# TensorE's program for eight experts without a loop, and the last one-hot turned inside the seventh expert

**Profile.** One profiled execution on the slowest core, in us unless ns is written; L12 is line 12 of the kernel. 1 busy time (PEld: TensorE's weight loads), 2 busy tenths in 40 slices (PEclk: granted clock), 3 DMA queues, 4 the chain that ended last, 5 costly groups with the idle time before them and its releaser, 6 DMA issues.

```text
span 1350.3 us, 18234 instructions
## 1 busy us (share of the span) xinstructions
PE 1291.9 (96%) x6606; PEld 1068.4 (79%) x6606; DVE 1107.3 (82%) x1032; ACT 963.2 (71%) x946; POOL 52.2 (4%) x74
## 2 busy tenths in 40 slices
PE   9999999999999999999899999989999979999985
PEld 8988888889988788777688877778877758887764
DVE  5647555566577999999888999978899987899997
ACT  6645544445675777898677799867789967778974
POOL 1200000000000110000000000000000000000200
PEclk9999999999999999999899999989999989999998
DMA  9925555544317999999999999999999999999980
GB/s 363 386 78 206 209 189 190 189 161 163 116 62 300 416 411 415 404 422 422 403 422 422 394 421 421 403 421 407 382 382 407 422 405 400 382 375 367 421 371 33
DMA packets 65186, 444.24 MB, mean 329 GB/s; under 512 B 7816, under 2 KB 8224, under 8 KB 13648
## 3 DMA queue, kind: packets, MB, share of 16 engines
q1 hardware_dynamic: 60336, 425.99, 79.2%
q0 software_dynamic: 4624, 17.03, 3.4%
q10 hardware_dynamic: 144, 0.07, 0.0%
HBM read 430.46 MB, written 12.59 MB: 328 GB/s over the span
## 4 chain that ended last, share of the span: by engine, by line
PE 66%; DVE 19%; issue 8%; ACT 4%; DMA 1%; SPq 0%; DVEq 0%; ACTq 0%
PE ps L591 16%; PE ps L593 15%; PE ps L592 15%; DVE wlo L1600 14%; PE ps L655 6%; PE ps L656 3%; PE ps L1169 3%; PE ps L1164 2%; PE ps L1105 2%; ACT whi L1538 1%; ACT whi L1209 1%; DMA raw<-w_dense 1%; PE ps L1045 1%; ACT raw L1265 1%; PE ps L808 1%
## 5 line engine op out<-in xcount | busy, mean ns | idle before, releaser
L1600 DVE TENSOR_TENSOR wlo<-raw,whi 128x2048 fp32r<-128x2048 f32 x395 | 894.6, 2287 | 144.3 <-ACT whi L1209 143.2
L1209 ACT ACTIVATE whi<-raw 128x2048 fp32r<-128x2048 f32 x232 | 444.3, 1916 | 152.9 <-PE ps L593 146.0
L1538 ACT ACTIVATE whi<-raw 128x2048 fp32r<-128x2048 f32 x164 | 306.1, 1909 | 18.4 <-PE ps L1164 16.0
L591 PE MATMUL ps<-whi,xt 128*128 128x512 f32 (+1 forms) x616 | 245.2, 398 | 11.0 <-DVE wlo L1600 9.5
L593 PE MATMUL ps<-whi,xt 128*128 128x512 f32 (+1 forms) x616 | 240.7, 391 | 0.0
L592 PE MATMUL ps<-wlo,xt 128*128 128x512 f32 (+1 forms) x616 | 240.7, 391 | 0.0
L591 PEld LDWEIGHTS ps<-whi,xt 128*128 128x128 f32 x616 | 117.3, 190 | 36.4 <-DVE wlo L1600 11.2
L593 PEld LDWEIGHTS ps<-whi,xt 128*128 128x128 f32 x616 | 117.2, 190 | 24.7
L592 PEld LDWEIGHTS ps<-wlo,xt 128*128 128x128 f32 x616 | 117.6, 191 | 22.9
L1169 PE MATMUL ps<-wlo,xt 128*128 128x512 f32 x448 | 125.1, 401 | 10.1 <-DVE wlo L1600 7.6
L655 PE MATMUL ps<-xt,whi 128*128 128x512 f32 x352 | 124.7, 399 | 0.0
(11 more groups left out here) (305 smaller groups left out, 1415.1 us busy)
## 6 DMA issues: line engine op xcount, KB each, us to landing
raw<-w_moe SPq DMA_DIRECT2D x336, 1024.0 KB, 15.0
raw<-w_dense SPq DMA_DIRECT2D x61, 1024.0 KB, 4.8
x_slots<-hth POOLq DMA_DIRECT2D x16, 256.0 KB, 12.6
raw<-vec_rows POOLq DMA_DIRECT2D x4, 1024.0 KB, 7.0
y_rows<-work SPq DMA_DIRECT2D x8, 512.0 KB, 12.2
raw<-w_dense SPq DMA_DIRECT2D x4, 512.0 KB, 6.9
biasb<-x_slots POOLq DMA_DIRECT2D x12, 128.0 KB, 7.1
x<-x_in SPq DMA_DIRECT2D x2, 512.0 KB, 5.3
```

The source lines that it names most:

```text
L591: mm(o, lh, rh, start=start, stop=False)
L1209: A(unit(whi, j), raw[:, slot * UNIT:(slot + 1) * UNIT], ACT.Copy).then_inc(hi_rdy, 1)
L1538: A(unit(whi, j), raw[:, s * UNIT:(s + 1) * UNIT], ACT.Copy).then_inc(hi_rdy, 1)
L1600: dve.tensor_tensor(unit(wlo, j), raw[:, slot * UNIT:(slot + 1) * UNIT], unit(whi, j).bitcast(F32), ALU.subtract).then_inc(lo_rdy, 1)
```

**Timings so far.**

- time, median of 3 runs (lowest to highest): 1363.86 us (1363.31 to 1364.35)
- the profiled execution's own time: 1352.12 us
- its span, first to last instruction: 1350.3 us
- TensorE matmuls busy: 1291.9 us (96%)
- VectorE busy: 1107.3 us (82%)
- ScalarE busy: 963.2 us (71%)
- DMA, 657 to 870 us: 416 GB/s, share 1.01
- mean granted TensorE clock: 0.990

**Reference program.**

```python
def swiglu(x, w_gate, w_up, w_down):
    return jnp.dot(jax.nn.silu(jnp.dot(x, w_gate)) * jnp.dot(x, w_up), w_down)

def moe_swiglu(x, w_router, w_gate, w_up, w_down):
    logits = jnp.dot(xt, w_router).astype(jnp.float32)
    top_logit, top_e = lax.top_k(logits, TOP_K)
    gate = jax.nn.softmax(top_logit, axis=-1)
...
    def expert_block(args):
        xb, e = args
        return swiglu(xb, w_gate[e], w_up[e], w_down[e])
...
    out = jax.ops.segment_sum(y_rows, row_tok, num_segments=n_tok)
```

**Patch.** TensorE's loop over the pairs becomes a Python loop, so its program holds four pairs one after the other, with constants in the waits. The wait for the last one-hot and its two transposes move from ahead of expert 6 to behind unit 3 of it. The programs of the other engines stay as they are; ScalarE's and VectorE's own loops remain.

```diff
-            def expert(e, again=False):
+            def expert(e, again=False, before_last=False):
...
                     r.then_inc(w_used, 1)
+                    if j == 3 and before_last:
+                        pe.wait_ge(oh_rdy, 2)
+                        turn_onehot()
                     if j == 1 and again:
                         scatter(e, 0)
...
             first_gather()
-            with pe.Fori(0, PAIRS - 1) as n:
-                expert(n * 2)
-                small_expert(n * 2 + 1, n)
-            pe.wait_ge(oh_rdy, 2)
-            turn_onehot()
-            expert(N_EXP - 2)
-            small_expert(N_EXP - 1, PAIRS - 1, True)
+            for n in range(PAIRS):
+                expert(n * 2, before_last=n == PAIRS - 1)
+                small_expert(n * 2 + 1, n, n == PAIRS - 1)
             scatter_last(N_EXP, 1)
```

**Estimate beforehand.** The prediction took TensorE to set the pace in the experts. Gains of 4.3 us each at experts 2 and 4 and 7.5 at expert 6, together 16 us, less about one, gave 1349 us, range 1344.5 to 1357.

**Outcome.** Faster: a run takes 1.3% less time than it did.

| | before | after |
|---|---|---|
| time, median of 4 runs (lowest to highest) | 1363.74 us (1363.31 to 1364.35) | 1346.13 us (1345.58 to 1347.44) |
| ratio, 95% interval | | 0.9872 [0.9855, 0.9889] |
| the profiled execution's own time | 1352.12 us | 1345.68 us |
| its span | 1350.3 us | 1343.9 us |

The change makes the kernel 17.6 us faster. The two traces differ by 6.4 us only, for the profiled execution of before was of another kind than its timed runs. Executions of one and the same kernel come in two lengths some 13 us apart, by whether VectorE waits in expert 7 for the rows that GpSimd's indirect DMAs pick. The timed runs of both kernels in the table are all of the long kind, the profiled execution of before is of the short kind, and that of after of the long.

The account below looks back on a forecast made before the run.

Parts of the forecast that it names:

- TensorE sets the pace: In the experts, an even expert's unit takes TensorE 2.8 us, more than VectorE's 2.29 us for a low part.
- The pause at experts 2 and 4 is the return of the loop: Where experts 2 and 4 start, 3.7 us between half-ready gathered rows and first matmul are the loop's branch and body fetch.
- The one-hot need not be turned ahead of expert 6: At expert 6, units 0 and 1 run during the one-hot wait; 8.0 us less 0.5 for transposes gives 7.5 us.
- Size of a loop return: At experts 2 and 4, 3.7 + 1.4 us, less about 0.8 for low-part waits, gives 4.3 us each.
- the half clock behind the pause: After each pause the first seven matmuls take 3.14 us instead of 1.7; a shorter pause should save 1.4 us.
- the shorter pause: At experts 2 and 4, the loop written out removes 3.7 us of TensorE's idle time before the first matmul.
- the low parts of units 1 and 2: At experts 2 and 4, waiting on these takes back about 0.8 us of each start's gain.
- The microsecond taken off for full transfer queues: About one us deducted from the total gain, as transfers run close to full (416 GB/s at share 1.01).
- The strongest way to end slower: Fetching the longer program through full DMA queues stalls TensorE several times for 4.5 us within looped pairs, ending near 1372 us.

**Why the prediction was right.**

The prediction gave 1349 us with a range of 1344.5 to 1357; the kernel took 1346.13 us. The main cause of the gain is that TensorE no longer stands idle at the starts of experts 2, 4 and 6: its waits of 4.6, 4.5 and 7.6 us there became 1.0 us each, and the matmuls behind them run at the full clock. With the loop alone written out the kernel took 1354.1 us, with the one-hot alone moved 1356.8, with both 1346.1, from 1363.7.

- **TensorE sets the pace, so idle time at a pair's start goes straight into the end.** It did: the trace gains 5.10, 5.46 and 7.34 us over the three starts, 17.9 together, and 17.6 us arrive in the timed runs.
- **The pause at experts 2 and 4 is the return of the loop, and not the low part that the profile names.** It held. In the trace of the kernel before, the branch at the end of TensorE's loop took 6.00 and 5.88 us at the two returns, the first of them until some 0.3 us ahead of expert 2's first matmul, and 0.08 us where the loop was left. Part of it passed while TensorE still worked for the expert before. Arithmetic on the loop's register is not the cause, at 0.03 to 0.05 us an instruction. A loop of one turn around the three written-out pairs had pauses of 1.0 us and took 1347.0 us, but does not bear on the register, as TensorE's register instructions were gone there too. The jump itself and the fetch of the code behind it were not told apart. The Trainium skill, Runtime: NRT & Kernel Launch, Instruction fetch mechanics, says that a taken branch to a page outside the sequencer's window has to fetch it before going on; the trace agrees, with 6.00 and 5.88 us for the branch where it was taken and 0.08 us where it was not.
- **The one-hot need not be turned ahead of expert 6.** It held: predicted 7.5 us, gained 7.34; with that half alone, 6.8 us in the timed runs.
- **Size of a loop return: 4.3 us predicted, 5.1 and 5.5 measured.** The term that was mis-sized is the half clock behind the pause. By the starts of the same matmuls in both traces, the shorter pause gained 3.5 and 3.4 us (3.7 predicted), the full clock behind it 2.2 and 2.6 us (1.4 predicted), and the wait for unit 2's low part took back 0.7 and 0.6 us (0.8 predicted for the low parts of units 1 and 2); together these are the 5.1 and 5.5 us. The 1.4 us were taken from expert 6, where the granted clock was 0.50 for 3.2 us after the pause; at experts 2 and 4 it was 0.50 for 4.8 and 6.0 us. In a second trace of the kernel before, an execution of 1364.24 us, the full clock was worth 1.6 and 2.2 us at the same two starts, and the returns 4.7 and 5.3 us in all. So this term differs from execution to execution, and the figure of one start does not size it for another.
- **The microsecond taken off for full transfer queues was not lost.** The transfers run at 417 to 422 GB/s at these starts, with a share of 1.00 to 1.02, and ScalarE, which takes the weights first, has no wait for a transfer of weights in the trace of after. The wait that did appear in the trace of after, 13.2 us for the picked rows, has its like in a long execution of before (12.6 us), so it cancels.
- **A step that was missed:** the profiled execution of before was 11.7 us shorter than the timed runs, and the prediction took its rows from the one and its starting time from the others without asking why. It did no harm here only because the 11.7 us lay in expert 7 and not where the change acts. The strongest way to end slower, stalls of 4.5 us in fetching the longer straight program, did not occur: in the trace of after, TensorE's longest wait between 470 and 1340 us is 12.7 us, behind VectorE's wait for the picked rows, and the next is 1.2 us.

**What to carry to other kernels.**

- A loop whose return falls on the engine that sets the pace costs more than its idle time: here 3.4 to 3.5 us of pause, and then 1.6 to 2.6 us more because TensorE came back at half its granted clock. Written out, the same code ran through; leaving the loop took 0.08 us. Not every return costs this: the branch of ScalarE's loop over the same pairs took 0.04 to 0.05 us in all three turns. Why one took 6 us and the other 0.05, no run here shows.
- When the releaser that the profile names cannot be what the instruction needs, compute when its true inputs were ready, and look at the branch among the engine's own instructions; the difference here was the loop.
- If a profiled execution is shorter than the timed runs by more than their spread, trace the kernel again before building on the rows: a wait may be missing from them.

**What the hardware showed that was not expected.**

The four indirect DMAs that pick the rows took either about 2 us each on GpSimd or 9 to 14. GpSimd's timeline, first of the kernel with only the loop written out, a short execution:

```profile
1237.39 2.02 POOL L569 DMA_INDIRECT biasb<-y_rows,mx  x1 [158.67 <-issue]
1239.72 1.85 POOL L569 DMA_INDIRECT biasb<-y_rows,mx  x1 [0.30 <-issue]
1241.87 1.84 POOL L569 DMA_INDIRECT biasb<-y_rows,mx  x1 [0.30 <-issue]
1244.01 1.89 POOL L569 DMA_INDIRECT work<-y_rows,mx  x1 [0.30 <-issue]
```

then of the changed kernel, a long one:

```profile
1230.33 8.94 POOL L569 DMA_INDIRECT biasb<-y_rows,mx  x1 [152.23 <-issue]
1239.58 13.52 POOL L569 DMA_INDIRECT biasb<-y_rows,mx  x1 [0.30 <-issue]
1253.40 11.32 POOL L569 DMA_INDIRECT biasb<-y_rows,mx  x1 [0.30 <-issue]
1265.02 1.00 POOL L569 DMA_INDIRECT work<-y_rows,mx  x1 [0.30 <-issue]
```

and VectorE's, of the same execution:

```profile
1238.21 0.41 DVE L2142 TENSOR_TENSOR htmp<-htmp,ps 128x256 f32<-128x256 f32 x1
...
1252.09 0.40 DVE L2142 TENSOR_TENSOR htmp<-htmp,ps 128x256 f32<-128x256 f32 x1
...
1254.96 8.88 DVE L1599 TENSOR_TENSOR wlo<-raw,whi 128x2048 fp32r<-128x2048 f32 x4
1277.02 0.75 DVE L2017 SCALAR_TENSOR_TENSOR acc<-biasb,rec,acc 128x512 f32<-128x512 f32 x1 [13.17 <-DMA work<-y_rows,mx]
```

The first and the second indirect DMA end 0.6 to 0.7 us after an instruction of VectorE that reads one of its inputs from `ps`, TensorE's accumulators, and only the other from SBUF, the memory in which the other tiles lie. The third ends 0.9 us after VectorE has run out of low parts at 1263.84, and the fourth, with VectorE idle, takes 1.00 us. With the picked sums moved later in the changed kernel VectorE was busy longer, and the fourth took 13.57 us. All four then ended 0.5 to 0.7 us after an instruction of the same line, L2142. So in the long executions VectorE's low parts hold up GpSimd, which in turn holds up VectorE for 13 us. The Trainium skill, SBUF — State Buffer, Who interferes with whom, states that a VectorE instruction with two inputs in SBUF contends with a GpSimd instruction that reads SBUF; a low part has two such inputs, and the traces agree with it as far as the long executions go. Why the same indirect DMAs took 1.85 us beside the same low parts in the short executions, no run here shows.
